# Moving weight pieces into the last units of a phase, in a two-block transformer kernel in split fp32

## The chip, the cores and the metric

The kernel runs on one core of a Trainium2 chip. The metric is the device time of one execution in microseconds; each time stands as the median of some runs. The core has five engines that work at the same time and wait for each other through semaphores: TensorE (matrix products), VectorE, ScalarE and GpSimd (elementwise work), and SyncE, which here only issues DMA transfers.

## The reference

Two blocks run one after the other on an activation of 256 tokens by 2048 features, all in float32.

```
first_block:
  xn = rms_norm(x); proj = xn @ w_in
  four branches of width 512: rglru, pool, shortconv, forgetting attention
  branches = einsum(ys, w_branch)                 # 4 x (512 -> 2048)
  merged = sum(sigmoid(gate_logits) * branches)
  x = x + merged @ w_out
  x = x + square(relu(rms_norm(x) @ w_mlp_up)) @ w_mlp_down      # 2048 -> 8192 -> 2048
second_block:
  proj = rmsnorm(h) @ w_in
  ya = dilated_mixture_attention(...) @ w_branch_a ; yb = stick_breaking_attention(...) @ w_branch_b
  mix = (sigmoid(gla) * ya + sigmoid(glb) * yb) @ w_out ; h = h + rmsnorm(mix)
  up = causal_conv(rmsnorm(h) @ w_up) ; f = (gelu(gate) * value) @ w_down ; h = h + rmsnorm(f)
  h = h + sigmoid(h @ w_ple_gate) * (p @ w_ple_in)
```

## The kernel before

**Data.** Activations are kept transposed: features on the 128 partitions, 256 tokens along the free axis, 16 feature tiles for 2048. Each fp32 operand is split into a high part (what the reduced type fp32r holds) and a low part (the rest). A product is high x high + high x low + low x high. `act_a` and `act_b` hold the split activations (high in columns 0 to 255 of a tile, low in 256 to 511).

**Pieces.** Weights come in pieces of 512 x 256 (512 KB) through a ring of four buffers (`RING = 4`). For each piece, in this order: SyncE issues the transfer into `raw` once the piece four before has been split (L631); ScalarE casts it to `w_high` once the transfer has landed and TensorE has used the piece four before (L1046, `high_ready`); VectorE subtracts, `w_low = raw - w_high` (L1579, `split_done`); TensorE makes 16 matmuls or more of it (L671 and L676; in the mixing phases L666, L668 and L676, 24 matmuls of 256 columns) and counts `w_used`.

**Units and phases.** A unit is one 256-wide slice of an output: four pieces in most phases (`ppu` = 4), one in the mixing phases (`ppu` = 1), three in the last down projection. PSUM has two banks for units, so TensorE starts a unit only when the sum of the unit two before has been taken out (`summed`). A phase is a list of units with one epilogue. `plan()` lists the phases in order: `..., gates_a3, mix_a3, w_out, mlp_up0, ...` in the first block, `stick, gates_b0, mix_b0, gates_b1, mix_b1, w_out2_0, w_out2, ..., ffn_up0, ffn_down0, ffn_up1, ffn_down1, ffn_up2, ffn_down2, ...` in the second.

**Mixing phases.** In `mix_a3` (8 units, 4 branches per output slice) and `mix_b1` (8 units, 2 branches) VectorE multiplies each unit's product with its gate: the first branch of a slice straight into `merged` (L1705), the others into `summ` (L1713), which GpSimd adds to `merged` (L2273). Of the merged tiles, 12 (8 in `mix_b1`) were finished by earlier phases and only wait to be split for the next phase: ScalarE makes their high parts (L1310), VectorE the low parts (L1588 in `early_low`). The last tiles are split as their slices end, by `high_merged` on ScalarE (L1123) and `merged_low` on VectorE.

**Order of the work.** Each engine runs its own fixed list, written out by the program. `threaded` is the list for mixing phases and `upconv`: the first pieces of a phase, then the pending epilogue of the phase before, then per unit the epilogue's steps with a later piece behind each. It returns the last unit's epilogue, to be run in the next phase. `skewed` is the list for most others: pieces of a unit, then the epilogue of the unit before. `first_pair` and `down` / `down_sums` write out the entries of `w_out2_0` and `ffn_down2`. `fed` is a generator of pieces and epilogues from which the attention code takes a few at a time (`take(fill, n)`).

**Waits of TensorE that matter.** `need_m` lets w_out's first three pieces start when tiles 0 to 11 are split (`m_low`) and the fourth when the last unit is done; `need_m2` does the same with 8 tiles; `after_phase` asks for so many finished epilogues of the phase before, for the fourth piece of ffn_down0 and ffn_down1 all of them. In the attention parts it waits for whole projection phases: `epi_done` at `unit0 + 6 + 2` for `stick`, and ScalarE at the same count for `proj_b`.

Of the kernel before, what the change touches and what calls it, by code (L numbers as in the profile page):

```python
# [25 lines left out]
S = 256  # L26
# [16 lines left out]
LEAD = 3  # L43
# [190 lines left out]
def build(nc, A, out):  # L234
# [4 lines left out]
    with ExitStack() as ctx:  # L239
# [169 lines left out]
        def skewed(eng, pending, ph, pieces, epilogue, started=False, once=None, first=None):  # L409
# [10 lines left out]
            if pending:  # L420
                pending()
            if first:
                first(ph, 0, 0, ph.ppu - 1)
# [19 lines left out]
        def threaded(eng, pending, ph, piece, stages, started=0, once=None, begin=0):  # L443
# [18 lines left out]
            def body(i, end=False):  # L462
                for j in range(U - 1 if end else U):
                    steps = stages(ph, i, j)
                    for s in range(max(len(steps), ph.ppu)):
                        if s < len(steps):
                            steps[s]()
                        if s < ph.ppu and (j + ahead < U or not end):
                            if j + ahead < U:
                                piece(ph, i, j + ahead, s)  # L470
                            else:
                                piece(ph, i + 1, j + ahead - U, s)
            over(eng, body, begin, last)
            body(last, True)

            def finish():
                for step in stages(ph, last, U - 1):
                    step()
            return finish
# [163 lines left out]
        def _(pe):  # L643
# [175 lines left out]
            for c in range(BT):  # L819
# [8 lines left out]
                else:  # L828
                    pe.wait_ge(lru_act, BT)
                for q in range(2):  # L830
# [125 lines left out]
            for h in range(SLOTS):  # L956
                pe.wait_ge(y_high, 20 + h)
                pe.wait_ge(epi_done, BY["stick"].unit0 + 6 + 2)
# [73 lines left out]
        def _(act):  # L1032
# [81 lines left out]
            def stages(ph, i, j):  # L1114
# [9 lines left out]
                if k in ("branch4s", "branch2s"):  # L1124
                    nb = 4 if k == "branch4s" else 2
                    here = [lambda: None]
# [128 lines left out]
            for c in range(BT):  # L1255
                act.wait_ge(epi_done, BY["proj_b"].unit0 + 2 + 6)
# [32 lines left out]
            def one(pend, ph, started=False, once=None):  # L1289

                if ph.kind.startswith("branch") or ph.kind in ("upconv", "store") and ph.name != "ffn_down0":
                    return threaded(act, pend, ph, piece, stages, int(started), once)
# [9 lines left out]
            def merge_phases(names, pend, last_gates, buf, n):  # L1302

                pend = phases(names, pend, LEAD)
                gates = BY[last_gates]

                def merged_high():
                    act.wait_ge(w_used, end_piece(gates, gates.bodies - 1, gates.U - 1))
                    for t in range(n):
                        nc.scalar.copy(buf[:, t, 0:S], PJ[:, 16 + t, :]).then_inc(m_high, 1)  # L1310
                return one(pend, BY[names_last(names)], False, merged_high)

            def names_last(names):

                return names[-1].replace("gates", "mix")
# [5 lines left out]
            pend = merge_phases(MERGE_A, pend, "gates_a3", act_a, 12)  # L1321
            pend = phases(["w_out"], pend)
# [47 lines left out]
            pend = merge_phases(MERGE_B, ended.pop(), "gates_b1", act_b, 8)  # L1370
# [43 lines left out]
            def first_pair(ph, then, pend):  # L1414

                order = steps(ph)
                for j, s in order[0:3]:
                    piece(ph, 0, j, s)
                pend()
                for j, s in order[3:8]:  # L1420
# [8 lines left out]
            def down(pend, split):  # L1429
# [5 lines left out]
                pend()  # L1435
                for j, s in order[3:8]:
# [132 lines left out]
        def _(dve):  # L1569
# [112 lines left out]
            def stages(ph, i, j):  # L1682
# [8 lines left out]
                def gated():  # L1691
# [20 lines left out]
                    else:  # L1712
                        nc.vector.tensor_tensor(s2, total, gate, ALU.mult).then_inc(summed, 1)  # L1713
                        if k.endswith("s"):
                            take(early, 1)
                            if i == ph.bodies - 1 and j == ph.U - 1:
                                merged_low(ph, i, j)
                                take(early)
# [31 lines left out]
                if k == "upconv":  # L1750
                    return [total, taps, product, rest]
                return [gated] if k.startswith("branch") else [total]

# [35 lines left out]
            def one(pend, ph, started=False, once=None):  # L1789

                if ph.kind.startswith("branch") or ph.kind in ("upconv", "store") and ph.name != "ffn_down0":
                    return threaded(dve, pend, ph, piece, stages, int(started), once)
# [159 lines left out]
            pend = one(pend, BY["mix_a3"], False, lambda: take(early, 4))  # L1952
            pend = phases(["w_out"], pend)
# [51 lines left out]
            take(fill, 2)  # L2005
# [5 lines left out]
            scale_q(0)  # L2011
            for h in range(SLOTS):
# [28 lines left out]
            pend = one(pend, BY["mix_b1"])  # L2041
# [415 lines left out]
```

## Time and profile before

| what | value |
|---|---|
| median of 3 runs | 2948.34 us (2947.45 to 2948.97) |
| the profiled execution | 2947.66 us, span of its instructions 2945.6 us |
| TensorE matmul | 2920.3 us busy, 99% of the span, 17298 matmuls |
| VectorE | 1922.7 us, 65% |
| ScalarE | 1511.9 us, 51% |
| GpSimd | 235.2 us, 8% |
| DMA | 545.94 MB, 185 GB/s |

PE is TensorE, DVE VectorE, ACT ScalarE, POOL GpSimd, SP SyncE. A name such as L1579 is a line of the kernel before; `w_low<-raw,w_high` are the tiles written and read. The span runs from the first to the last instruction. In a timeline, neighbouring instructions of one kind are merged (x3), and the bracket is the idle time of the engine just before, with what ended it.

### The profile page before, as it was taken

The page shows a single profiled execution, that of the slowest core. Times are in us where ns is not written, and L with a number is a line of the kernel's source. Part 1 is how long each engine was busy: PE and PEld are TensorE (multiplying, and loading weights), DVE is VectorE, ACT ScalarE, POOL GpSimd, SP SyncE. Part 2 cuts the span into 40 slices and gives each one's busy share as a digit, 9 for nine tenths or more (in the row PEclk, how much of TensorE's full clock was granted, in tenths as well). Part 3 has the DMA queues.
Part 4 walks back from the last instruction along what each step waited for, and adds up shares of the span by engine and source line. Part 5 has one row for each costly group of instructions (what it writes and reads, how often), then busy time and mean ns, then how long its engine had stood idle before and what let it go on. Part 6 is the DMA issues. An engine that isn't in the chain of part 4 may idle for free. (4 is left out here: it accounts for less than half of the span.)

```text
span 2945.6 us, 48845 instructions
## 1 busy us (share of the span) xinstructions
PE 2920.3 (99%) x17298; PEld 2572.5 (87%) x17298; DVE 1922.7 (65%) x2200; ACT 1511.9 (51%) x1892; POOL 235.2 (8%) x199
## 2 busy tenths in 40 slices
PE   8999999999999999999999999999999999999999
PEld 7888898988888888888888888988888888888888
DVE  6596665656665656656656666655787567757775
ACT  5576654454544444444544446545665455545564
POOL 3010020102101010000200000001000000010021
PEclk9999999999999999999999999999999999999999
DMA  8666667666566566666565555656565666566555
GB/s 239 164 179 181 171 187 222 185 178 192 186 191 189 186 192 192 190 188 189 182 194 184 166 160 164 187 178 207 157 207 177 195 191 186 186 191 187 185 157 172
DMA packets 543782, 545.94 MB, mean 185 GB/s; under 512 B 17224, under 2 KB 542032, under 8 KB 543664
## 3 DMA queue, kind: packets, MB, share of 16 engines
q1 hardware_dynamic: 541184, 537.32, 59.5%
q0 software_dynamic: 2480, 7.10, 0.9%
q8 instruction: 68, 1.11, 0.2%
q14 instruction: 50, 0.41, 0.0%
HBM read 542.25 MB, written 2.11 MB: 185 GB/s over the span
## 5 line engine op out<-in xcount | busy, mean ns | idle before, releaser
L1579 DVE TENSOR_TENSOR w_low<-raw,w_high 128x1024 fp32r<-128x1024 f32 x1016 | 1265.3, 1259 | 788.8 <-ACT w_high L1046 783.9
L1046 ACT CAST w_high<-raw 128x1024 fp32r<-128x1024 f32 x1016 | 1054.5, 1050 | 999.9 <-PE ps_gemm L676 949.5
L671 PE MATMUL ps_gemm<-act_a,w_high 128*128 128x512 f32 x4448 | 1435.5, 395 | 13.8 <-DVE act_a L1784 10.0
L671 PE MATMUL ps_gemm<-act_b,w_high 128*128 128x512 f32 x3208 | 1044.8, 395 | 3.0 <-DVE w_low L1579 2.4
L676 PEld LDWEIGHTS ps_gemm<-act_a,w_low 128*128 128x128 f32 x4608 | 862.5, 188 | 152.4
L676 PE MATMUL ps_gemm<-act_a,w_low 128*128 128x256 f32 x4608 | 992.4, 279 | 0.0
L676 PE MATMUL ps_gemm<-act_b,w_low 128*128 128x256 f32 x3520 | 778.8, 279 | 0.0
L671 PEld LDWEIGHTS ps_gemm<-act_a,w_high 128*128 128x128 f32 x4448 | 713.9, 188 | 59.8 <-issue 12.9
L676 PEld LDWEIGHTS ps_gemm<-act_b,w_low 128*128 128x128 f32 x3520 | 652.4, 189 | 96.9
L671 PEld LDWEIGHTS ps_gemm<-act_b,w_high 128*128 128x128 f32 x3208 | 524.4, 188 | 46.4 <-issue 1.8
L1649 DVE TENSOR_TENSOR summ<-ps_gemm,bcopy 128x512 f32<-128x512 f32 x220 | 150.6, 684 | 8.5 <-ACT bcopy L1061 8.5
L1061 ACT COPY bcopy<-ps_gemm 128x512 f32<-128x512 f32 x241 | 139.7, 580 | 27.5 <-PE ps_gemm L676 27.5
L2287 POOL TENSOR_TENSOR proj<-proj,summ 128x512 f32 x32 | 41.4, 1293 | 992.9 <-DVE summ L1649 992.9
L1729 DVE SCALAR_TENSOR_TENSOR gates<-summ,params,gates 128x254 f32<-128x254 f32 (+1 forms) x176 | 77.2, 481 | 17.1 <-ACT gates L1143 9.4
L1660 DVE TENSOR_TENSOR summ<-summ,rstd 128x512 f32<-128x512 f32 x120 | 83.1, 692 | 4.2
L2273 POOL TENSOR_TENSOR proj<-proj,summ 128x512 f32 x32 | 56.1, 1754 | 368.0 <-DVE summ L1713 367.7
L666 PE MATMUL ps_gemm<-act_b,w_high 128*128 128x256 f32 x312 | 81.9, 284 | 1.1 <-DVE summ L1713 1.0
L668 PE MATMUL ps_gemm<-act_b,w_high 128*128 128x256 f32 x312 | 81.5, 283 | 0.0
L1101 ACT CAST act_a<-summ 128x512 f32 (+1 forms) x32 | 19.9, 623 | 96.8 <-DVE summ L1673 96.8
L666 PEld LDWEIGHTS ps_gemm<-act_b,w_high 128*128 128x128 f32 x312 | 59.8, 192 | 1.7 <-DVE w_low L1579 1.0
L1088 ACT ACTIVATE gates<-summ 128x512 f32<-128x512 f32 (+1 forms) x40 | 25.3, 633 | 69.5 <-DVE summ L1660 69.4
L668 PEld LDWEIGHTS ps_gemm<-act_b,w_high 128*128 128x128 f32 x312 | 59.8, 192 | 0.0
(281 smaller groups left out, 1210.8 us busy)
## 6 DMA issues: line engine op xcount, KB each, us to landing
raw<-in_w_in SPq DMA_DIRECT2D x352, 512.0 KB, 4.2
raw<-in_w_up SPq DMA_DIRECT2D x176, 512.0 KB, 3.5
raw<-in_w_mlp_up SPq DMA_DIRECT2D x128, 512.0 KB, 3.9
raw<-in_w_mlp_down SPq DMA_DIRECT2D x128, 512.0 KB, 3.5
raw<-in_w_down SPq DMA_DIRECT2D x88, 512.0 KB, 3.5
raw<-in_w_out SPq DMA_DIRECT2D x64, 512.0 KB, 4.8
raw<-in_w_branch SPq DMA_DIRECT2D x32, 512.0 KB, 4.3
raw<-in_w_ple_gate SPq DMA_DIRECT2D x32, 512.0 KB, 3.4
```

The source lines that it names most:

```text
L666: nc.tensor.matmul(ps[:, g, t, 0:S], wh[:, at, o:o + P], high(x), start=first, stop=False, skip_group_check=True)
L668: nc.tensor.matmul(ps[:, g, t, 0:S], wh[:, at, o:o + P], x[:, S:2 * S], start=False, stop=False, skip_group_check=True)
L671: nc.tensor.matmul(ps[:, g, t, :], wh[:, at, o:o + P], x, start=first, stop=False, skip_group_check=True)
L676: return nc.tensor.matmul(ps[:, g, t, 0:S], wl[:, at, o:o + P], high(x), start=False, stop=final, skip_group_check=True)
L1046: nc.scalar.copy(wh[:, at, :], raw[:, at, :]).then_inc(high_ready, 1)
L1061: nc.scalar.copy(bcopy[:, g], ps[:, g, :, S:2 * S]).then_inc(b_copied, 1)
L1579: nc.vector.tensor_tensor(wl[:, at, :], raw[:, at, :], wh[:, at, :].bitcast(F32), ALU.subtract).then_inc(split_done, 1)
L1649: nc.vector.tensor_tensor(s2, A_half, bcopy[:, g], ALU.add).then_inc(summed, 1)
L1660: nc.vector.tensor_tensor(s2, s2, r2, ALU.mult).then_inc(scaled, 1)
L1729: last = nc.vector.scalar_tensor_tensor(out=y[:, t, sh:S], in0=summ[:, g, t, 0:S - sh], scalar=pcol("conv_w2", c0 + t + 88 * tap), in1=y[: ...
L2273: nc.gpsimd.tensor_tensor(d, d, s2, ALU.add).then_inc(merged if split else epi_done, 1)
L2287: nc.gpsimd.tensor_tensor(d, d, s2, ALU.add).then_inc(epi_done, 1)
```

## The change

All edits are to the order of the lists and to the counts waited for; every instruction of data work is kept. The first two pieces of the next phase (w_out, w_out2_0) are given to `threaded` as `tail` and stand behind the epilogues of units 5 and 6 of mix_a3 and mix_b1; the next two stand inside the last unit's epilogue on VectorE (`finish(between)`), between the gate product and the low part of the last merged tiles. On ScalarE the pending high parts are no longer one block of 12 or 8 but 4 or 2 at the start and two per unit. In ffn_down0, ffn_down1 and ffn_down2 the fourth piece stands ahead of the last step of the pending epilogue. `scale_q(0)` stands ahead of two pieces of fill. Three waits ask for single units instead of a whole phase, and TensorE gets one more wait ahead of the transposes of the first attention.

```diff
@@ skewed
             if first:
                 for s in range(ph.ppu - 1):
                     first(ph, 0, 0, s)
-            if pending:
+            if first:
+                pending(lambda: first(ph, 0, 0, ph.ppu - 1))
+            elif pending:
                 pending()
-            if first:
-                first(ph, 0, 0, ph.ppu - 1)
@@ threaded
                                 piece(ph, i + 1, j + ahead - U, s)
+                        elif s < ph.ppu and tail:
+                            tail(j + ahead - U)
             over(eng, body, begin, last)
             body(last, True)
-            def finish():
-                for step in stages(ph, last, U - 1):
+            def finish(between=None):
+                steps = stages(ph, last, U - 1)
+                for step in steps[:-1]:
                     step()
+                if between:
+                    between()
+                steps[-1]()
             return finish
@@ TensorE, first attention
+                pe.wait_ge(epi_done, BY["proj_b"].unit0 + 2 + 5 + c // 2)
                 for q in range(2):
                     last = nc.tensor.transpose(pm[:, 1, q * P:q * P + P], PJ[:, 28 + c, q * P:q * P + P], ident)
@@ TensorE, stick-breaking
-                pe.wait_ge(epi_done, BY["stick"].unit0 + 6 + 2)
+                pe.wait_ge(epi_done, BY["stick"].unit0 + 5 + h // 2 + 2)
@@ ScalarE, stages of the mixing phases
-                    here = [lambda: None]
+                    here = [lambda: None] + ([lambda: take(early, 2)] if k.endswith("s") else [])
@@ ScalarE, first attention
-                act.wait_ge(epi_done, BY["proj_b"].unit0 + 2 + 6)
+                act.wait_ge(epi_done, BY["proj_b"].unit0 + 2 + 3 + c // 2)
@@ ScalarE
+            def early_high(last_gates, buf, n):
+                gates = BY[last_gates]
+                act.wait_ge(w_used, end_piece(gates, gates.bodies - 1, gates.U - 1))
+                for t in range(n):
+                    nc.scalar.copy(buf[:, t, 0:S], PJ[:, 16 + t, :]).then_inc(m_high, 1)
+                    yield
+            def first_of(ph):
+                order = steps(ph) if woven(ph) else [(0, s) for s in range(ph.ppu)]
+                return lambda n: piece(ph, 0, *order[n])
-            pend = merge_phases(MERGE_A, pend, "gates_a3", act_a, 12)
-            pend = phases(["w_out"], pend)
+            pend = phases(MERGE_A, pend, LEAD)
+            early = early_high("gates_a3", act_a, 12)
+            pend = one(pend, BY["mix_a3"], False, lambda: take(early, 4), first_of(BY["w_out"]))
+            piece(BY["w_out"], 0, 0, 2)
+            piece(BY["w_out"], 0, 0, 3)
+            pend()
+            pend = one(None, BY["w_out"], True)
@@ ScalarE, mix_b1; first_pair; down
+            pend = one(pend, BY["mix_b1"], False, lambda: take(early, 2), first_of(BY["w_out2_0"]))
-                for j, s in order[0:3]:
+                for j, s in order[2:4]:
                     piece(ph, 0, j, s)
                 pend()
-                for j, s in order[3:8]:
+                for j, s in order[4:8]:
                     piece(ph, 0, j, s)
...
-                pend()
-                for j, s in order[3:8]:
+                pend(lambda: piece(d, 0, *order[3]))
+                for j, s in order[4:8]:
                     piece(d, 0, j, s)
@@ VectorE, stages of the mixing phases
-                            if i == ph.bodies - 1 and j == ph.U - 1:
-                                merged_low(ph, i, j)
-                                take(early)
+                def last_low():
+                    merged_low(ph, i, j)
+                    take(early)
...
+                if k.endswith("s") and i == ph.bodies - 1 and j == ph.U - 1:
+                    return [gated, last_low]
@@ VectorE
-            pend = one(pend, BY["mix_a3"], False, lambda: take(early, 4))
-            pend = phases(["w_out"], pend)
+            pend = one(pend, BY["mix_a3"], False, lambda: take(early, 4), first_of(BY["w_out"]))
+            def second():
+                piece(BY["w_out"], 0, 0, 2)
+                piece(BY["w_out"], 0, 0, 3)
+            pend(second)
+            pend = one(None, BY["w_out"], True)
@@ VectorE, stick-breaking
-            take(fill, 2)
             def scale_q(h):
                 dve.wait_ge(y_done, 20 + h)
                 nc.vector.tensor_scalar(PJ[:, 20, :], G[:, h, :], HD2_SCALE, None, ALU.mult).then_inc(s_q, 1)
             scale_q(0)
+            take(fill, 2)
@@ VectorE, mix_b1; first_pair; down_sums
-            pend = one(pend, BY["mix_b1"])
+            pend = one(pend, BY["mix_b1"], False, None, first_of(BY["w_out2_0"]))
...
-                for j, s in order[0:3]:
-                    piece(ph, 0, j, s)
-                pend()
-                for j, s in order[3:8]:
+                def second():
+                    for j, s in order[2:4]:
+                        piece(ph, 0, j, s)
+                pend(second)
+                for j, s in order[4:8]:
                     piece(ph, 0, j, s)
...
-                pend()
-                for j, s in order[3:8]:
+                pend(lambda: piece(d, 0, *order[3]))
+                for j, s in order[4:8]:
                     piece(d, 0, j, s)
```

## Rows read from the trace of the kernel before

**Rows 1.** The page, busy us, share of the span and instructions of each engine.

```profile
PE 2920.3 (99%) x17298; PEld 2572.5 (87%) x17298; DVE 1922.7 (65%) x2200; ACT 1511.9 (51%) x1892; POOL 235.2 (8%) x199
```

**Rows 2.** Span and mean granted TensorE clock.

```profile
core 0: 2945.6 us, clock 1.000
```

**Rows 3.** Waits of TensorE: us in total, times, longest.

```profile
PE ps_gemm L671 <- DVE act_a L1784: 10.0, 4, 8.7
PE ps_gemm L671 <- DVE w_low L1579: 3.4, 5, 1.0
```

**Rows 4.** Timeline, TensorE: start, us, instruction, [idle before <- releaser].

```profile
656.64 0.28 PE L668 MATMUL ps_gemm<-act_b,w_high 128*128 128x256 f32 x1
656.76 0.40 PE L676 MATMUL ps_gemm<-act_b,w_low 128*128 128x256 f32 x2
657.99 0.38 PE L666 MATMUL ps_gemm<-act_b,w_high 128*128 128x256 f32 x1 [0.83 <-DVE summ L1713]
...
674.02 0.73 PE L671 MATMUL ps_gemm<-act_a,w_high 128*128 128x512 f32 x2 [1.00 <-DVE w_low L1579]
...
1769.59 0.67 PE L960 MATMUL ps_small<-proj,gates 128*128 128x256 f32 x2 [1.29 <-DVE proj L2010]
...
2001.95 0.70 PE L671 MATMUL ps_gemm<-act_b,w_high 128*128 128x512 f32 x2 [0.87 <-DVE w_low L1579]
...
2005.63 0.73 PE L671 MATMUL ps_gemm<-act_b,w_high 128*128 128x512 f32 x2 [0.64 <-DVE summ L1713]
...
2559.10 0.73 PE L671 MATMUL ps_gemm<-act_b,w_high 128*128 128x512 f32 x2 [0.48 <-DVE w_low L1579]
```

**Rows 5.** Timeline, ScalarE, first half of mix_a3.

```profile
651.27 3.78 ACT L1310 CAST act_a<-proj 128x256 fp32r<-128x256 f32 x12
654.95 3.90 ACT L1046 CAST w_high<-raw 128x1024 fp32r<-128x1024 f32 x4
```

**Rows 6.** Timeline, VectorE, units 1 to 3 of mix_a3.

```profile
657.17 0.68 DVE L1713 TENSOR_TENSOR summ<-ps_gemm,gates 128x512 f32<-128x512 f32 x1
...
658.11 1.22 DVE L1579 TENSOR_TENSOR w_low<-raw,w_high 128x1024 fp32r<-128x1024 f32 x1
659.24 0.68 DVE L1713 TENSOR_TENSOR summ<-ps_gemm,gates 128x512 f32<-128x512 f32 x1
...
660.69 2.34 DVE L1579 TENSOR_TENSOR w_low<-raw,w_high 128x1024 fp32r<-128x1024 f32 x1
662.95 0.68 DVE L1713 TENSOR_TENSOR summ<-ps_gemm,gates 128x512 f32<-128x512 f32 x1
```

**Rows 7.** Timeline, GpSimd, the same stretch.

```profile
658.21 2.27 POOL L2273 TENSOR_TENSOR proj<-proj,summ 128x512 f32 x1 [92.38 <-DVE summ L1713]
```

**Rows 8.** Timeline, TensorE, first piece of a looped phase.

```profile
1486.19 0.81 PE L671 MATMUL ps_gemm<-act_b,w_high 128*128 128x512 f32 x2
```

**Rows 9.** The page, DMA issues: KB each, median us from issue to landing.

```profile
raw<-in_w_out SPq DMA_DIRECT2D x64, 512.0 KB, 4.8
```

**Rows 10.** Timeline, VectorE, between the last two units of mix_b1.

```profile
2000.58 3.50 DVE L1579 TENSOR_TENSOR w_low<-raw,w_high 128x1024 fp32r<-128x1024 f32 x3 [1.31 <-ACT w_high L1046]
```

**Rows 11.** Timeline, VectorE, start of ffn_down1.

```profile
2555.41 0.69 DVE L1743 TENSOR_TENSOR gates<-gates 128x512 f32<-128x512 f32 x1
2556.87 0.69 DVE L1588 TENSOR_TENSOR act_b<-gates,act_b 128x512 fp32r<-128x512 f32 x1 [0.77 <-ACT act_b L1154]
```

**Rows 12.** Timeline, ScalarE, start of ffn_down1.

```profile
2556.21 0.62 ACT L1154 CAST act_b<-gates 128x512 fp32r<-128x512 f32 x1 [2.67 <-DVE gates L1743]
```

**Rows 13.** Timeline, VectorE, ahead of the first stick-breaking head.

```profile
1754.78 0.69 DVE L1658 TENSOR_TENSOR gates<-summ,rstd 128x512 f32<-128x512 f32 x1
...
1760.82 0.42 DVE L1588 TENSOR_TENSOR act_a<-proj,act_a 128x256 fp32r<-128x256 f32 x1 [0.50 <-ACT act_a L1350]
...
1768.55 0.69 DVE L1658 TENSOR_TENSOR gates<-summ,rstd 128x512 f32<-128x512 f32 x1
```

**Rows 14.** Timeline, ScalarE, first attention.

```profile
210.40 0.42 ACT L1257 ACTIVATE gates<-proj 128x256 f32<-128x256 f32 x1 [1.90 <-DVE proj L1658]
```

More of the change, by code:

```diff
@@ L441, in skewed, with threaded @@
             return lambda: epilogue(ph, last, U - 1)
-        def threaded(eng, pending, ph, piece, stages, started=0, once=None, begin=0):
+        def threaded(eng, pending, ph, piece, stages, started=0, once=None, begin=0, tail=None):
             U, last = ph.U, ph.bodies - 1
@@ L1287, in _, with one @@
             pend = ended.pop()
-            def one(pend, ph, started=False, once=None):
+            def one(pend, ph, started=False, once=None, tail=None):
                 if ph.kind.startswith("branch") or ph.kind in ("upconv", "store") and ph.name != "ffn_down0":
-                    return threaded(act, pend, ph, piece, stages, int(started), once)
+                    return threaded(act, pend, ph, piece, stages, int(started), once, 0, tail)
                 first = piece if ph.name in ("ffn_down0", "ffn_down1") else None
@@ L1300, in phases @@
                 return pend
-            def merge_phases(names, pend, last_gates, buf, n):
-                pend = phases(names, pend, LEAD)
+            def early_high(last_gates, buf, n):
                 gates = BY[last_gates]
[L1307 to L1315, printed above, removed]
+                act.wait_ge(w_used, end_piece(gates, gates.bodies - 1, gates.U - 1))
[5 more added lines that the diff above has]
+                return lambda n: piece(ph, 0, *order[n])
             def skip_first(ph, once=None):
                 return one(None, ph, True, once)
-            pend = merge_phases(MERGE_A, pend, "gates_a3", act_a, 12)
-            pend = phases(["w_out"], pend)
+            pend = phases(MERGE_A, pend, LEAD)
[5 more added lines that the diff above has]
+            pend = one(None, BY["w_out"], True)
             pieces(BY["mlp_up0"], 0, 0)
@@ L1369, in _ @@
             take(fill)
-            pend = merge_phases(MERGE_B, ended.pop(), "gates_b1", act_b, 8)
+            pend = phases(MERGE_B, ended.pop(), LEAD)
+            early = early_high("gates_b1", act_b, 8)
+            pend = one(pend, BY["mix_b1"], False, lambda: take(early, 2), first_of(BY["w_out2_0"]))
             def ple_high(half, before):
@@ L1751, in stages, with first_of @@
                     return [total, taps, product, rest]
+                if k.endswith("s") and i == ph.bodies - 1 and j == ph.U - 1:
+                    return [gated, last_low]
                 return [gated] if k.startswith("branch") else [total]
+            def first_of(ph):
+                order = steps(ph) if woven(ph) else [(0, s) for s in range(ph.ppu)]
+                return lambda n: piece(ph, 0, *order[n])
             def merged_low(ph, i, j):
@@ L1787, in _, with one @@
                 piece(p0, 0, 1, s)
-            def one(pend, ph, started=False, once=None):
+            def one(pend, ph, started=False, once=None, tail=None):
                 if ph.kind.startswith("branch") or ph.kind in ("upconv", "store") and ph.name != "ffn_down0":
-                    return threaded(dve, pend, ph, piece, stages, int(started), once)
+                    return threaded(dve, pend, ph, piece, stages, int(started), once, 0, tail)
                 first = piece if ph.name in ("ffn_down0", "ffn_down1") else None
```

## The prediction

> **What bounds the kernel now.** I read the page's busy shares first: TensorE is busy 2920.3 of 2945.6 us, at a granted clock of 1.000, that is the 2.4 GHz level, all through [rows 1, 2]. No matmul is added or removed, so all that the change can win lies in the 25.3 us of TensorE idle time. The second view is who TensorE waited for. Its largest line, 10.0 us for L1784, is the start of the program, which the diff does not touch; the 3.4 us in five waits for w_low (L1579) are what it aims at [rows 3]. The third view is TensorE's timeline at each wait [rows 4]. The bracket there understates a stall: matmuls of 256 columns start 0.12 us apart (656.64, 656.76), yet each is shown for 0.28, so 0.16 us of every gap is covered by the modelled end. A stall is therefore the bracket plus 0.16, and after most of them the next matmul is another 0.10 late (0.38 at 657.99 against 0.28 at 656.64).
>
> Nine such stalls lie where the diff works [rows 4]. Three are not shown there, since they repeat a form: 666.94 (bracket 0.06), 2290.83 (0.48) and 2782.87 (0.57).
>
> - entry and inside of mix_a3: 0.83 + 0.16 = 0.99 at 657.99, and 0.06 + 0.16 = 0.22 at 666.94, which follows from the same delay;
> - mix_a3 to w_out: 1.00 + 0.16 + 0.10 = 1.26 at 674.02;
> - first head of the stick-breaking part: 1.29 + 0.16 = 1.45 at 1769.59;
> - mix_b1 to w_out2_0: 0.87 + 0.16 = 1.03 at 2001.95, and 0.64 + 0.16 + 0.10 = 0.90 at 2005.63;
> - fourth piece of ffn_down0, ffn_down1, ffn_down2: 0.74, 0.74, and 0.57 + 0.16 = 0.73 at 2782.87.
>
> The sum is 8.05 us, or 0.27% of the time. That is the ceiling.
>
> **Part 1, mix_a3 and w_out.** ScalarE casts 12 merged tiles in one block of 3.78 us (651.27) and only then makes the high part of the fourth unit's piece (654.95) [rows 5]. VectorE therefore reaches that unit's w_low at about 656.0 and the gate product of unit 1 (L1713) at 657.17 [rows 6]; TensorE needs the product before unit 3, and gets it 0.82 us after its start, 657.99 [rows 4]. With four casts (12 x 0.31 us becomes 4 x 0.31) and then the piece, the cast of the piece begins 8 x 0.31 = 2.5 us earlier, at 652.5. VectorE then makes its fifth low tile and w_low, and starts L1713 at about 655.4 (w_low takes 1.14 from start to start, 658.11 to 659.24 [rows 6]). The product is out at 656.2; TensorE ends unit 2 at 657.0. The 0.99 us are gone with 0.8 to spare.
>
> From there I carried VectorE forward by the starts it shows in the old run, all 1.74 us earlier. One unit costs it 0.60 (L1713) + 0.34 (one low tile) + 1.14 (w_low) = 2.08 when GpSimd is quiet. When GpSimd's add (L2273) collides, it costs 662.95 - 659.24 = 3.71 us [rows 6, 7], against the 24 x 0.12 = 2.88 that TensorE takes for a unit. So VectorE loses ground in units 1 to 3 and regains it in unit 4, whose product needs no add. By this count gate product 4 starts at 664.4 (TensorE wants it out by 665.6), product 5 at 667.3 (668.5), w_out's first piece, now behind product 5, is split by 669.5 to 670.6, and product 6 starts between 669.4 and 670.5 and is out by 671.3 at the latest. TensorE ends mix_a3 at 671.4 instead of 672.9 and finds both. The second w_out piece is split by 673.7 (wanted 674.2), the third, behind product 7, by 676.9 (wanted 677.0), the last low tiles by 679 (wanted before the fourth piece, 679.8). Slack is 0.1 us at two places. The start of a looped phase costs 0.18 even when nothing is late (the pair at 1486.19 takes 0.81 [rows 8], the one at 674.02 only 0.73 although it carries the 0.10, so 0.18), and in the old run it hid under the stall. Of 0.99 + 0.22 + 1.26 = 2.47 us I take 2.0; bounds 0.5 (both tight places lose a full collision, 2 x 1.1 us, less the slack) and 2.5.
>
> At this place a rule of the Trainium skill speaks against the change ("SBUF — State Buffer", on port arbitration): a VectorE operation with two SBUF inputs and a GpSimd operation that reads SBUF share a port pair, and whichever issues second is blocked until the first ends. The trace agrees: the w_low at 660.69 took 2.34 against 1.22, with the add beside it, and the add at 658.21 took 2.27 because a w_low had started 0.10 before it [rows 6, 7]. By that rule each moved split, now directly behind the product that starts an add, is exposed, and if it lost every time the kernel would take 2952.1 us; that is the second rival below.
>
> The raw pieces are no limit: SyncE issues a transfer when the piece four before is split, for w_out's first at about 657.6, and it lands in 4.8 us (median) [rows 9], by 662.5, against a cast at 664. ScalarE's casts two per unit cost 0.62 us a unit in an engine that is busy 51% of the span [rows 1]; they are hidden behind TensorE's 2.88 per unit, and if VectorE caught up with them they would cost at most 0.3 once.
>
> **Part 2, mix_b1 and w_out2_0.** The same edit with 8 casts. Here three splits stand in a block at 2000.58, after the last unit but one, and the last product (L1713) only behind them [rows 10]. Both stalls, 1.03 and 0.90, come from that block. After the change pieces 0 and 1 sit behind products 5 and 6. This phase alternates a product with an add and one without, and my count keeps VectorE inside TensorE's 2.88 per unit: product 5 at 1995.4, piece 0 split by 1997.5 (with a collision 1998.7; wanted 2000.9), piece 1 by 2000.3, product 7 out by 2002.0 (wanted 2003.7). Slack is over 1 us, so I take 1.8 of 1.93; bounds 0.7 and 1.95.
>
> **Part 3, fourth piece of ffn_down0, 1 and 2.** Today VectorE makes the product L1743 at 2555.41, waits 0.77 for ScalarE's cast, makes the low part L1588 at 2556.87 and the fourth w_low only behind that, at 2557.82 [rows 11]. ScalarE was idle for the 2.67 us before its cast at 2556.21 [rows 12]. The fourth cast (1.05) fits in this hole, w_low runs 2556.0 to 2557.2 in VectorE's own hole, and L1588 moves back to 2557.2, done 2557.9. TensorE wants the piece at 2558.46; for ffn_down0 and 1 this piece also waits for L1588, so 0.5 us is the slack. The next w_low moves back by nothing (four stood in a row there, three remain). I take 0.7 each, 2.1 in all; bounds 1.8 and 2.2.
>
> **Part 4, stick-breaking.** TensorE's first score product waits for the scaled query (L2010), which VectorE makes behind two pieces of fill and the epilogue of the last projection unit (L1658 at 1768.55). What it reads was complete with the L1588 at 1760.82, and unit 4, which the new wait asks for, at 1755.5 (L1658 at 1754.78) [rows 13]. Moved ahead, the scaling is done by 1761.6; TensorE ends its piece at 1768.15 and goes on. The next consumer, VectorE's copy of the scores, can start behind L1658, at 1769.2, against 1770.52 now, so it moves by about as much as TensorE. I take 1.4; bounds 1.2 and 1.45. For heads 2 and 3 the wait is the old one.
>
> **Part 5, waits per unit in the first attention.** ScalarE's squares stood 1.90 us for the last projection unit (L1257 at 210.40) [rows 14] and start earlier; TensorE had no idle time there, so nothing is won. The four added waits of TensorE ask for unit 4 or 5, done long before; behind each stand the transposes and all later matmuls. A satisfied wait is not shown apart in the trace: bound 0 to 0.10 each, the extra lateness of a delayed pair; I take 0.1 for all, since the transposes follow a pair that already waits.
>
> **Sum.** 2.0 + 1.8 + 2.1 + 1.4 - 0.1 = 7.2 us; with all upper bounds 8.1, with all lower ones 3.8. The profiled execution took 2947.66 us (span 2945.6), which gives 2940.5; the median of three is 2948.34, 0.68 above it, which gives 2941.1. I forecast 2941.1. What a measurement of this kernel can tell from no change is about 0.2%, 5.9 us: the border lies at 2942.4.
>
> **Rivals.**
>
> *A stall moves on inside mix_a3.* VectorE is already slower than TensorE in a unit with a collision (3.71 against 2.88). If products 6 and 7 come late, part 1 yields 0.5 and part 2 loses one collision, 0.7: 0.5 + 0.7 + 2.1 + 1.4 - 0.1 = 4.6 us, 2943.7. For it: slack of 0.1 at two places. Against: the first collision of the old run was won by VectorE. Chance 0.22.
>
> *The port pair decides everything (slower).* If GpSimd's add gets in ahead of every split in the 7 units behind the first of both phases, each costs 3.71 - 2.88 = 0.83 to TensorE: 14 x 0.83 = 11.6 us in place of the 4.4 us of stalls in parts 1 and 2, against 3.4 won in parts 3 to 5: 3.8 slower, 2952.1. The point is a matter of 0.1 us: the add at 658.21 came 0.10 behind the split. Against it, unit 4 of mix_a3 and every other unit of mix_b1 have no add. Chance 0.03.
>
> *Small effects do not add up.* A stall removed shows another limit just behind it, such as the landing of a raw piece that TensorE reaches sooner, in one or two of the places; half of the sum remains, 3.6 us, 2944.7. Against it: in steady stretches TensorE is at 100% with the same transfers. Chance 0.10.
>
> The forecast (6.3 to 8.1 won) has 0.65.
>
> **How the numbers follow.** Faster by over 0.2% (below 2942.4): the forecast's 0.65 and a few hundredths of the first rival, whose cost may be half: 0.69. Within: 0.28. Slower: 0.03. The range reaches from 2940.0 (all upper bounds, 2940.2, and a little scatter) to 2944.6, which takes in the first rival and most of the third.
>
> **What would show it.** Right: no bracket at the start of unit 3 of mix_a3, of w_out, of w_out2_0 and of its second piece, nor at the fourth ffn_down pieces; in TensorE's list w_low falls from 3.4 us to under 0.5 and L2010 is gone; w_out starts near 671.5. Step by step: the cast of unit 3's piece at 652.5, product 1 at 655.4, the scaling near 1761. Wrong: a bracket behind L1713 in units 5 to 7 of mix_a3 (first rival); w_low at 2.3 us in most units of both phases (second); brackets with a DMA as releaser (third). The time itself is wrong above 2944.6, or if TensorE's idle sum falls by less than 4 us.

## The result

The changed kernel takes 2939.61 us (median of 11 runs, 2937.82 to 2942.48). The kernel before, run beside it, takes 2946.97 us (11 runs, 2946.61 to 2948.97); three of those are the runs whose median, 2948.34, stood ahead of the prediction. The ratio is 0.9972 with an interval of 0.9964 to 0.9980: 0.28% faster. Forecast were 2941.1 us, a range of 2940.0 to 2944.6, and 0.25% faster. The measured median lies 0.39 us below the range, so the range missed. The direction was right, and all the forecast stalls went.

The profiled execution of the changed kernel took 2937.82 us, its span is 2936.0 us (2945.6 before), at the same granted clock of 1.000. TensorE's waits after, to be read against [rows 3]; columns are us in total, times, longest:

```profile
PE ps_gemm L677 <- DVE act_a L1804: 9.2, 2, 8.8
PE ps_gemm L677 <- DVE act_a L2098: 1.8, 1, 1.8
PE ps_small L814 <- DVE gates L1888: 1.2, 2, 0.9
PE ps_gemm L677 <- DVE act_a L2094: 1.0, 2, 0.8
PE ps_gemm L672 <- DVE summ L1725: 0.2, 1, 0.2
PE ps_gemm L677 <- DVE w_low L1591: 0.2, 1, 0.2
```

(L677 is the old L671, L672 the old L666, L1591 the old L1579, L1725 the old L1713.) The w_low line fell from 3.4 us in five waits to 0.2 in one, and the wait for the scaled query is gone. The 0.2 that is left is another wait, at 25.7 us: it lies in the start of the program, where nothing was edited and where executions differ. The other lines stand for places that waited before too.

**Where the time went, part by part.** The two programs have the same 17298 matmuls in the same order, so the start of the n-th matmul can be compared between two traces. The difference changes in steps, at the edited places and at one more:

| stretch | step, us | stalls counted before |
|---|---|---|
| first 40 us (nothing edited, differs between executions) | -0.90 | |
| mix_a3 to w_out | -2.73 | 2.47 |
| first stick-breaking head | -1.55 | 1.45 |
| mix_b1 to w_out2_0 | -2.03 | 1.93 |
| ffn_down0, ffn_down1, ffn_down2 | -0.75, -0.75, -0.81 | 0.74, 0.74, 0.73 |
| everywhere else, together | under 0.05 | |

The edits give 8.62 us. The last row matters: no stall moved on to a later place.

Three of the joints, TensorE's timeline of the changed kernel: unit 3 of mix_a3 (656.10), w_out (670.50) and the first stick-breaking scores (1764.51), where [rows 4] had brackets of 0.83, 1.00 and 1.29:

```profile
655.86 0.40 PE L682 MATMUL ps_gemm<-act_b,w_low 128*128 128x256 f32 x2
656.10 0.28 PE L672 MATMUL ps_gemm<-act_b,w_high 128*128 128x256 f32 x1
...
670.25 0.40 PE L682 MATMUL ps_gemm<-act_b,w_low 128*128 128x256 f32 x2
670.50 0.63 PE L677 MATMUL ps_gemm<-act_a,w_high 128*128 128x512 f32 x2
...
1764.51 0.59 PE L967 MATMUL ps_small<-proj,gates 128*128 128x256 f32 x2
```

Each follows the pair before it by 0.24 or 0.25 us, the pace inside a piece.

VectorE in mix_a3 of the changed kernel, gate products 1 to 3 and then 5 to 7, against [rows 6]:

```profile
654.44 0.68 DVE L1725 TENSOR_TENSOR summ<-ps_gemm,gates 128x512 f32<-128x512 f32 x1
...
656.51 0.68 DVE L1725 TENSOR_TENSOR summ<-ps_gemm,gates 128x512 f32<-128x512 f32 x1
...
657.96 2.34 DVE L1591 TENSOR_TENSOR w_low<-raw,w_high 128x1024 fp32r<-128x1024 f32 x1
660.23 0.68 DVE L1725 TENSOR_TENSOR summ<-ps_gemm,gates 128x512 f32<-128x512 f32 x1
...
666.36 0.69 DVE L1725 TENSOR_TENSOR summ<-ps_gemm,gates 128x512 f32<-128x512 f32 x1 [0.20 <-DVEq L1711]
...
667.30 1.22 DVE L1591 TENSOR_TENSOR w_low<-raw,w_high 128x1024 fp32r<-128x1024 f32 x1
668.44 0.68 DVE L1725 TENSOR_TENSOR summ<-ps_gemm,gates 128x512 f32<-128x512 f32 x1
...
669.88 2.34 DVE L1591 TENSOR_TENSOR w_low<-raw,w_high 128x1024 fp32r<-128x1024 f32 x1
672.14 0.68 DVE L1725 TENSOR_TENSOR summ<-ps_gemm,gates 128x512 f32<-128x512 f32 x1
```

The whole stretch lies 0.9 us earlier than in the old trace; with that added back, product 1 starts at 655.3 (forecast 655.4), product 5 at 667.3 (667.3), product 6 at 669.3 (669.4 to 670.5, so 0.1 ahead of the forecast's stretch). w_out's first split (667.30) got in ahead of GpSimd's add and took 1.22; the second (669.88) came behind one (669.84) and took 2.34, and TensorE did not wait for it.

### The profile page after: what moved, and what is told of

Read it like the earlier page. It is cut to its first block and busy times, and to the rows that moved or that the text cites. A ratio compares the mean times of both kernels' runs of the same rounds, so it can differ in the third digit from the quotient of the medians.

```text
span 2936.0 us, 48849 instructions
## 1 busy us (share of the span) xinstructions
PE 2917.6 (99%) x17298; PEld 2571.4 (88%) x17298; DVE 1923.5 (66%) x2200; ACT 1511.2 (51%) x1892; POOL 238.3 (8%) x199
## 3 DMA queue, kind: packets, MB, share of 16 engines
q8 instruction: 68, 1.11, 0.2%
## 5 line engine op out<-in xcount | busy, mean ns | idle before, releaser
L1591 DVE TENSOR_TENSOR w_low<-raw,w_high 128x1024 fp32r<-128x1024 f32 x1016 | 1268.5, 1261 | 784.1 <-ACT w_high L1053 779.1
L677 PE MATMUL ps_gemm<-act_a,w_high 128*128 128x512 f32 x4448 | 1435.1, 395 | 12.3 <-DVE act_a L1804 9.2
L677 PE MATMUL ps_gemm<-act_b,w_high 128*128 128x512 f32 x3208 | 1044.3, 395 | 0.0
L677 PEld LDWEIGHTS ps_gemm<-act_a,w_high 128*128 128x128 f32 x4448 | 713.6, 188 | 58.3 <-issue 12.9
L677 PEld LDWEIGHTS ps_gemm<-act_b,w_high 128*128 128x128 f32 x3208 | 524.4, 188 | 42.4
L672 PE MATMUL ps_gemm<-act_b,w_high 128*128 128x256 f32 x312 | 81.7, 283 | 0.2 <-DVE summ L1725 0.2
L672 PEld LDWEIGHTS ps_gemm<-act_b,w_high 128*128 128x128 f32 x312 | 59.9, 192 | 0.4 <-issue 0.4
```

The lines of the kernel that those rows point to most:

```text
L672: nc.tensor.matmul(ps[:, g, t, 0:S], wh[:, at, o:o + P], high(x), start=first, stop=False, skip_group_check=True)
L677: nc.tensor.matmul(ps[:, g, t, :], wh[:, at, o:o + P], x, start=first, stop=False, skip_group_check=True)
L1591: nc.vector.tensor_tensor(wl[:, at, :], raw[:, at, :], wh[:, at, :].bitcast(F32), ALU.subtract).then_inc(split_done, 1)
```

## The experiments

All are compared by the steps between traces described above; the time is given beside. Positions are those of matmuls, so the start, which varies, drops out. Up to the kernel with the pooling product later, each kernel ran once, and the kernel before once beside it; such a pair of times alone could not carry a reading of 1 us.

**The fourth piece alone.** The kernel before, with only these edits (and `finish(between)`, without which they do nothing):

```diff
-            if pending:
-                pending()
-            if first:
-                first(ph, 0, 0, ph.ppu - 1)
+            if first:
+                pending(lambda: first(ph, 0, 0, ph.ppu - 1))
+            elif pending:
+                pending()
...
-                pend()
-                for j, s in order[3:8]:
+                pend(lambda: piece(d, 0, *order[3]))
+                for j, s in order[4:8]:
```

> The kernel before with the fourth piece of ffn_down0, 1 and 2 ahead of the last step of the pending epilogue, and nothing else. Theory (the parts are independent, and a stall costs its bracket + 0.16 + 0.10): the matmuls move forward by 0.75, 0.75 and 0.81 us at the three places, 2.3 in all, and by nothing between them; the other six stalls stand as before. Rival (the stalls feed each other, part 3 owes something to the earlier ones): other steps than these. If the first 36 us also come out 0.9 us earlier here, as they did in the trace of the changed kernel, though no instruction there differs from before, the start varies by itself.

Measured: 2944.31 us (before 2947.22). Steps of 0.75, 0.75 and 0.81 us at the three places. Elsewhere there is one difference, 0.2 us gained little by little from 764 to 775 us. None of the other kernels shows it, and it stays unexplained. The first 40 us were 0.46 shorter. Part 3 is independent of the rest and worth 2.31 us. No edit touches the first 40 us, so the start varies by itself. VectorE at the start of ffn_down1, here from the trace of the changed kernel, which has the same edit, against [rows 11]:

```profile
2547.45 0.69 DVE L1756 TENSOR_TENSOR gates<-gates 128x512 f32<-128x512 f32 x1
2548.06 1.22 DVE L1591 TENSOR_TENSOR w_low<-raw,w_high 128x1024 fp32r<-128x1024 f32 x1
2549.19 0.68 DVE L1600 TENSOR_TENSOR act_b<-gates,act_b 128x512 fp32r<-128x512 f32 x1
2549.86 2.36 DVE L1591 TENSOR_TENSOR w_low<-raw,w_high 128x1024 fp32r<-128x1024 f32 x2
```

The hole of 0.77 us behind the product is filled by the fourth w_low, and the low part follows without a gap.

**The spread casts alone.** The kernel before, with

```diff
-                    here = [lambda: None]
+                    here = [lambda: None] + ([lambda: take(early, 2)] if k.endswith("s") else [])
...
-            pend = merge_phases(MERGE_A, pend, "gates_a3", act_a, 12)
+            pend = phases(MERGE_A, pend, LEAD)
+            early = early_high("gates_a3", act_a, 12)
+            pend = one(pend, BY["mix_a3"], False, lambda: take(early, 4))
```

and the same for mix_b1 with 8 and 2; the next phases' pieces stay where they were.

> The kernel before with the pending high parts spread over the units (4 or 2 at once, then two per unit), the pieces of w_out and w_out2_0 left where they were. Theory: the stall at unit 3 of mix_a3 (1.09 with its slow first matmul) goes, the one at w_out's start stays, since its w_low is still behind gate product 6: about 1.1 to 1.4 us won at mix_a3, 0 at mix_b1. Rival (the block of casts is the cause of all of it): 2.7 at mix_a3 and 2.0 at mix_b1.

Measured: 2944.01 us (before 2947.22). 1.81 us at mix_a3 and 1.10 at mix_b1. The theory (1.1 to 1.4, and 0) and the rival (2.7 and 2.0) both missed. TensorE's waits of this kernel from 600 to 2080 us:

```profile
PE ps_small L960 <- DVE proj L2022: 1.3, 1, 1.3
PE ps_gemm L671 <- DVE w_low L1591: 0.7, 1, 0.7
PE ps_gemm L671 <- DVE summ L1725: 0.6, 1, 0.6
```

The 0.7 is w_out's start (1.00 before), the 0.6 the second piece of w_out2_0. The stall of 1.03 at w_out2_0's first piece is gone with the casts alone. Its chain in the old trace: product 5 at 1996.53, the add at 1997.57, the cast of the merged tile at 1998.98, and only then ScalarE's cast of the piece, at 1999.50. With the casts spread, product 5 runs at 1993.16 and that cast at 1996.13. By then the whole program is 2.27 us ahead, so both are 1.1 us earlier within the phase, which is the stall. The splits still stand in one block here: an earlier product 5 is enough to remove this stall.

**The moved pieces alone.** The changed kernel with the casts back in one block:

```diff
-            pend = one(pend, BY["mix_a3"], False, lambda: take(early, 4), first_of(BY["w_out"]))
+            pend = one(pend, BY["mix_a3"], False, lambda: take(early, 12), first_of(BY["w_out"]))
```

(ScalarE's list; 8 for mix_b1, and `here` as before.)

> The changed kernel with the pending high parts back in one block. Theory: unit 3 of mix_a3 stalls by 0.99 again and, because VectorE then runs 1.7 us later through the phase, unit 6 and the start of w_out wait too: about 1.0 of the 2.73 us are kept, mix_b1 keeps all of its 2.03. Rival (moved pieces alone do it): over 2 us kept at mix_a3.

Measured: 2941.68 us (before 2947.22). 1.28 us are kept at mix_a3 (expected about 1.0), all 2.03 at mix_b1. Unit 3 and unit 6 of mix_a3 stall again as expected, but the start of w_out does not. Either edit alone removes the stall at w_out2_0's first piece: it needs both the late product 5 and pieces that stand behind it. Only the moved pieces remove the stall at its second piece. In mix_a3 only the casts remove the stall at unit 3, and only the moved pieces all of the stall at w_out. The two edits sum to 3.09 at mix_a3 and 3.13 at mix_b1, where together they give 2.73 and 2.03: they overlap.

This run showed something else. Behind the gap ahead of ple_gate_0 it lost 1.56 us. First the view by stretches (from and to, length, TensorE busy, granted clock, DMA share, GB/s), then TensorE's timeline:

```profile
2840.00:2850.00 10.00, 8.21 (x43) 0.83 0.16 52
2850.00:2860.00 10.00, 10.00 (x60) 1.00 0.34 105
```

```profile
2843.81 0.70 PE L677 MATMUL ps_gemm<-act_a,w_high 128*128 128x512 f32 x2 [1.79 <-DVE act_a L2098]
...
2844.59 0.63 PE L677 MATMUL ps_gemm<-act_a,w_high 128*128 128x512 f32 x2
...
2845.34 1.06 PE L677 MATMUL ps_gemm<-act_a,w_high 128*128 128x512 f32 x2
2846.20 0.63 PE L682 MATMUL ps_gemm<-act_a,w_low 128*128 128x256 f32 x2
2846.62 1.05 PE L677 MATMUL ps_gemm<-act_a,w_high 128*128 128x512 f32 x2
```

A tile's four matmuls take 1.28 us (2845.34 to 2846.62) instead of 0.70: the clock stood at the lower of its levels, 1.2 GHz, for a few microseconds. TensorE had been idle for 1.79 us before, and had worked again for more than 1 us, with the first tile (2843.81 to 2844.59) at 0.78, when the pace dropped. The mean clock of this run is 0.999. The other runs with 0.999 were not traced, so where the clock fell in them is not known.

**The scaling late, the wait per unit.** `take(fill, 2)` ahead of `scale_q(0)` again, in the changed kernel.

> The changed kernel with scale_q(0) behind the two pieces of fill again; TensorE's wait for single units is kept. Theory: TensorE waits for L2010's successor as before, all of the 1.55 us at the first stick-breaking head are lost and nothing else moves. Rival (the wait per unit was what counted): little is lost.

Measured: 2939.78 us (before 2947.22). 1.53 of the 1.55 us are lost and nothing else moves.

**The scaling early, the wait for all.** TensorE's wait back at `unit0 + 6 + 2`.

> The changed kernel with scale_q(0) early, but TensorE's wait ahead of the stick-breaking heads back at the whole projection (6 units). Theory: the last unit's L1658 ran at 1768.55 in the old trace and TensorE arrives at 1768.15 there, so it would wait for that line's end: about 0.9 to 1.1 of the 1.55 us are lost. Rival (only the order of scale_q counted): nothing is lost.

Measured: 2940.32 us (before 2948.73). 1.28 us are lost, a little more than expected (0.9 to 1.1), and the rival is out. The weaker wait alone is worth 0.02 us and the early scaling alone 0.27; both together give 1.55, because in the kernel before the two conditions ended within 0.2 us of each other (L1658 at 1769.24, the scaling at 1769.44).

**Without the waits per unit in the first attention.**

```diff
-                pe.wait_ge(epi_done, BY["proj_b"].unit0 + 2 + 5 + c // 2)
...
-                act.wait_ge(epi_done, BY["proj_b"].unit0 + 2 + 3 + c // 2)
+                act.wait_ge(epi_done, BY["proj_b"].unit0 + 2 + 6)
```

> The changed kernel without part 5: ScalarE waits for all of proj_b, TensorE has no wait of its own ahead of the transposes. Theory: nothing moves in TensorE's timeline from 190 to 400 us (0.00 to 0.02 us), so the added waits cost nothing and the weaker wait wins nothing. Rival (a satisfied wait costs TensorE): up to 0.1 us per transpose pair, 0.4 in all, is won here.

Measured: 2938.23 us (before 2948.73). From 190 to 420 us no step over 0.02. Part 5 is free and useless, as the theory has it.

**GpSimd's adds made twice.**

```diff
+                        if k.endswith("s"):
+                            nc.gpsimd.tensor_tensor(sqt[:, 0], d, s2, ALU.add)
                         nc.gpsimd.tensor_tensor(d, d, s2, ALU.add).then_inc(merged if split else epi_done, 1)
```

> The changed kernel with GpSimd's add made twice in mix_a3 and mix_b1 (the first into a buffer nobody reads), so that GpSimd holds the shared ports for 2.6 instead of 1.3 us per add; nothing waits for the extra add but GpSimd itself. It measures the price of the slower rival of the prediction. Theory (a VectorE operation with two SBUF inputs is blocked by the add): each of the three adds of four units in mix_a3 costs VectorE 1.2 us more, the slack there (about 1 us) is used up in unit 2, and mix_a3 loses 3 to 5 us; mix_b1, with one add in two units and more slack, loses 0 to 1.5. Rival (GpSimd is off the path): under 0.3 us lost in both.

Measured: 2943.48 us (before 2948.73). mix_a3 lost 4.11 us against the changed kernel, mix_b1 1.05. TensorE's waits from 640 to 720 us, where the changed kernel has none:

```profile
PE ps_gemm L677 <- DVE act_a L1600: 1.8, 1, 1.8
PE ps_gemm L672 <- DVE summ L1725: 1.4, 1, 1.4
```

These are two stalls, and they came to TensorE by two ways. The first, at unit 7 of mix_a3 (1.43 us idle at 669.75, a step of 1.7 us), came through VectorE: it was busy almost without a break while its w_low took 2.31 us in three units in a row, and its gate product was late. The second, at the fourth piece of w_out (1.85 us idle at 683.37, a step of 2.1 us), came in the main through GpSimd's own queue. The extra add has no consumer, but the add that counts stands behind it, and ScalarE's cast and VectorE's low part wait for that one:

```profile
677.50 2.06 POOL L2301 TENSOR_TENSOR sqt<-proj,summ 128x512 f32<-128x512 f32 x1 [0.17 <-issue]
679.52 2.27 POOL L2302 TENSOR_TENSOR proj<-proj,summ 128x512 f32 x1
681.90 0.62 ACT L1130 CAST act_a<-proj 128x512 fp32r<-128x512 f32 x1 [7.57 <-POOL proj L2302]
682.55 0.69 DVE L1600 TENSOR_TENSOR act_a<-proj,act_a 128x512 fp32r<-128x512 f32 x1 [1.91 <-ACT act_a L1130]
```

So the total is not the price of the slower rival, which is about VectorE alone: of the 4.1 us about 1.7 show its mechanism, in a phase where the rival had 5.8 with a collision in each of seven units. The Trainium skill's rule on the shared port pair ("SBUF — State Buffer", section "Who interferes with whom") has the later of two such operations wait until the first is done; the w_low of 2.3 us beside an add, against 1.2 without, agrees. What the rule leaves to the schedule is who comes first, and the slack decides what that costs: with single adds the slack was enough.

**The pooling product one piece later.** A further edit on top of the changed kernel:

```diff
                                  stop=True).then_inc(lru_ps, 1)
+                take(fill, 1)
                 pe.wait_ge(pooled, c + 1)
...
-                take(fill, 3)
+                take(fill, 2)
```

> The changed kernel, and in the first block's branches TensorE takes one more piece of fill between the gates' products and the pooling product, one fewer behind it. In the changed trace TensorE stalls there 1.12, 0.64 and 0.35 us for the pooled tile (L1888). Theory: a piece of 2.8 us covers each, 2.1 us are won between 138 and 198 us and kept to the end. Rival (ScalarE, which waits for the pooling product before its next casts, is late with them): the stall moves to w_low and less than half is won.

Measured: 2938.3 us (before 2948.73). 1.11 us won at the first of the three places and nothing at the two others. In the second round TensorE arrives earlier at the product ahead of the moved one and waits there instead (0.4 us, for L1875). Half of the expectation fell, by a wait that took the place of the one removed, though not the one that the rival named.

**The changed kernel again, five rounds.** No edit.

> The changed kernel itself, timed against the kernel before on the same chip, to part what the edits give from what a run brings with it. Theory (the edits give 8.6 us by the trace; the first 36 us vary by up to 1.2 us, and TensorE's granted clock falls behind the gap at 2840 us in some executions and then costs 1.5 us): the ratio is 0.9971 (8.6) where no clock fell, 0.9976 where it fell in all, and the times stand in two groups 1.5 us apart by their mean clock. Rival (the edits give what the forecast said, 7.2): ratio 0.99755 at a mean clock of 1.000 too.

Measured: 2939.29 us (8 runs), before 2947.65 (14 runs), ratio 0.9972 (0.9962 to 0.9983). By mean clock the spans (first to last instruction) part as follows:

| | clock 1.000 | clock 0.999 |
|---|---|---|
| before | 2945.5 us (mean of 9, 2944.9 to 2946.6) | 2946.9 (mean of 5) |
| changed | 2936.8 us (mean of 6, 2936.0 to 2937.7) | 2938.9 (mean of 2) |
| difference | 8.7 | 8.0 |

At an undisturbed clock the difference is what the trace's steps give, 8.6, and not the forecast's 7.2; the interval of the ratio alone (5 to 11 us) would not have told them apart. The groups stand 1.5 us (before) and 2.1 us (changed) apart on the mean, but those of the kernel before overlap (up to 2946.6 and from 2946.4), so the two groups of the theory are there, not cleanly. A mean clock of 0.999 occurs with the kernel before too (5 of 14 runs), so the change is not needed for it.

**TensorE kept busy in the gap.**

```diff
             gap(5, BY["ffn_down2_end"], BY["ple1"], 2)
+            for _ in range(7):
+                nc.tensor.matmul(pm[:, 0, 0:S], ones, common[:, 0:S], start=True, stop=True)
```

> The changed kernel with seven matmuls of a constant into an unread bank placed in TensorE's idle time of 1.9 us ahead of ple_gate_0. Theory (the clock falls because TensorE stands still there): no run has a mean clock under 1.000, and the median is 0.5 to 1.5 us below that of the changed kernel. Rival (the fall has nothing to do with this gap): the same share of runs at 0.999 and the same times.

Measured: 2939.38 us (7 runs), ratio 0.9971 (0.9960 to 0.9983). No run of the seven had a mean clock under 1.000; without the filler it was 8 of the changed kernel's 19. The median did not improve, since the seven products became 14 matmuls of 2.8 us in a gap of 1.9 and delayed ple_gate_0 by 1.0 us. That the idle time there brings the lower clock is supported, not proved. At the share of all runs, 8 in 19, seven undisturbed runs come by chance once in 46 times (0.58 to the seventh); but the share was not steady. Of the eight runs of the changed kernel taken beside these, only two had 0.999, and at that share seven undisturbed runs come by chance once in 7 or 8 times.

**Both kinds of gap shortened.** The kernel with the pooling product later, and in VectorE's list ahead of ple_gate_0:

```diff
-            for k in range(4):
-                add_norm(1, k)
-            for k in range(4):
-                low_x(1, None, k)
+            add_norm(1, 0)
+            for k in range(3):
+                add_norm(1, k + 1)
+                low_x(1, None, k)
+            low_x(1, None, 3)
```

> The changed kernel with the pooling product one piece later and, ahead of ple_gate_0, the low part of each tile directly behind the sum of the next tile instead of after four sums. Theory: 1.1 us from the first, as seen in the trace with that edit alone; TensorE starts ple_gate_0 1.8 us earlier, then starves between tiles (about 1.2 us of VectorE per tile against 0.7 of TensorE) and keeps 0.5 of it: 1.6 us in all. Rival: the second edit only spreads the stall and gives 0, 1.1 in all.

Measured: 2936.83 us (5 runs, 2936.72 to 2937.75), ratio to the kernel before 0.9964 (0.9950 to 0.9977); the changed kernel beside it took 2939.29. By steps: 1.11 us at the pooling product, and 0.39 at ple_gate_0, 1.50 in all. There TensorE starts 1.6 us earlier and loses 1.2 of it again in short waits within 9 us, a little more than expected (0.5 kept). TensorE's waits of this kernel:

```profile
PE ps_gemm L677 <- DVE act_a L1805: 8.8, 1, 8.8
PE ps_gemm L677 <- DVE act_a L2095: 1.1, 2, 0.8
PE ps_small L808 <- DVE gates L1875: 0.4, 1, 0.4
PE ps_gemm L677 <- DVE act_a L2099: 0.4, 2, 0.2
```

The 1.8 us of L2098 (L2099 here) have become 0.4 in two waits. The medians are 2.5 us apart, more than the steps. Part of the rest is the clock: all five runs had a mean clock of 1.000, and against the six runs of the changed kernel at 1.000 the mean span is 1.7 us shorter (2935.1 against 2936.8). This version has the lowest median of all that were run.

## Why the prediction was right or wrong

**What bounds, and which stalls go: right.** TensorE bounds the kernel, all nine stalls of the ceiling went, none moved on, and the three rivals did not occur.

**The size of a stall: too small. This step failed, and it set the low end of the range.** The step "a stall is the bracket plus 0.16, and after most of them the next matmul is another 0.10 late" is right, but I added the 0.10 only at four places of nine. The steps show it at the others too: 1.55 instead of 1.45, 0.81 instead of 0.73, 2.03 instead of 1.93, 2.73 instead of 2.47. That makes the ceiling 8.62 and not 8.05 (the terms as listed give 8.06), above the 8.1 that I had as the sum of all upper bounds.

**The deductions: not paid.** Part 1 took 0.47 off for the start of a looped phase and for two tight places. w_out started 0.25 us after the pair before it, at the plain pace, so the 0.18 read from 1486.19 belongs to that place and not to every looped phase. The tight places held: the first of the disputed collisions was won (667.30), and product 6 was out by 670.0 in the old trace's time, 1.3 us ahead of the latest moment that the forecast had for it (671.3). Parts 2 to 5 took off 0.13, 0.1, 0.05 and 0.1, for nothing: 0.85 with part 1. With the 0.57 of the point above the forecast of 7.2 was 1.4 us short of 8.62.

**The cause of the stall at 2001.95: incomplete.** "Both stalls come from that block" holds for the second piece. The first needed the block and a late product 5 together: the moved pieces alone remove it, and so do the spread casts alone, with the block left standing. The sum was not touched by it, since both edits were in.

**The port rule: the mechanism is there, the outcome was not.** In the forecast's count product 6 could slip by 1.1 us with nothing lost. With single adds nothing was lost, though some splits took 2.34. The doubled adds show that past the slack a VectorE that is held up does reach TensorE (1.7 us in mix_a3). What a collision in every unit would cost was not measured apart.

**The absolute time: two errors in one direction, and one thing against them.** The forecast stood on a median of three runs, 2948.34; eleven give 2946.97, 1.37 lower. That is the second step that failed: the range held the starting point as exact, but for 0.2 us. The gain was 1.42 larger than forecast. Both put the forecast too high, by 2.8 together: from 2946.97 the traced 8.62 lead to 2938.4, and the five runs at a mean clock of 1.000 do have a median of 2938.34. Against that stands what the forecast did not have at all: six of the eleven runs had a mean clock of 0.999, with a median of 2940.25, which raised the measured median by 1.3 to 2939.61. So 2939.61 is 1.5 below the forecast and not 2.8. That the forecast's 7.2 from the true starting point would give 2939.8, 0.2 off, is luck.

Either error alone would have left the time inside: with the true starting point the low end is 2938.7, and with the true stalls it is 2939.5. Single runs of one kernel scatter by 2.4 us (before) and 4.7 us (changed) over eleven runs, and this median of three was 1.4 off; a margin of 0.2 for that had no ground.

## What to carry to other kernels

When the bounding engine is 99% busy, list its stalls one by one and compare starts, not idle brackets: the nine stalls here cost their brackets plus about 0.26 us each. In a list written out by hand, look for bulk work put in front of a piece (12 or 8 casts) before looking at the place that stalls; part of the delay shows up a whole phase later, as at w_out2_0. An absolute forecast needs the scatter of the starting point in its range, also when each term of the sum is known to 0.1 us.

## What the runs showed of the hardware

- The first 40 us differ by up to 1.6 us between the 13 traces (the 151st matmul starts at 38.4 to 39.9 us), though none of the edits touches them; two traces of the changed kernel itself differ by 0.5.
- TensorE's clock fell to 1.2 GHz shortly behind 1.79 us of idle time in one traced execution, which cost 1.56 us, and did not fall behind the same gap in the ten other traces that have it. Of the changed kernel's 19 timed runs, 8 had a mean clock of 0.999.
- A w_low on VectorE (two inputs in SBUF) takes 2.3 us instead of 1.2 beside a GpSimd add of fp32, and the add 2.27 instead of 1.29 when the w_low started first. Extra adds that nobody waits for, three per four units, cost TensorE 4.1 us in one phase: 1.7 through VectorE, most of the rest because the add that counts stood behind them.
- A matmul from `ones` in plain fp32 appears as two matmuls of 256 columns that start 0.2 us apart; one on fp32r operands appears as one, 0.12 us from start to start.
